# The sliding-window layer and the second feed-forward trunk in one block, with the output projection accumulated in PSUM per attention unit

### Which function is being tuned?

```python
z = h @ o_w_in[li]                       # 1024 -> 1536: q 1024, k 256, v 256
q, k, v = ...
q = partial_rope(q, pos)
k = partial_rope(k, pos)
s = jnp.einsum('nbqkgd,nbskd->nbkgqs', qb, kk).astype(f32) * SWA_SCALE
s = jnp.where(mask[None, :, None, None], s, NEG)
p = sink_softmax(s, sink).astype(v.dtype)
o = jnp.einsum('nbkgqs,nbskd->nbqkgd', p, vv)
mix = o @ o_w_out[li]                    # 1024 -> 1024
x = x + mix
h = rmsnorm(x, norm_ffn[layer])
g = h @ w_gate ; u = h @ w_up            # 1024 -> 2816 each
out = (jax.nn.gelu(conv(g)) * u) @ w_down
x = x + out
```

### What does the change do?

The sliding layer's four engine programs become functions that the trunk's block calls first, so both run in one block. The output projection's weights get a buffer of their own (`wo`, 4 MB, loaded in four parts among the input slabs), and after each attention unit its two feature groups are multiplied into eight accumulators that share PSUM banks 4, 5 and 1; each bank is zeroed once by a product with a zero matrix. The order of projection tiles changes, two tiles are rotated by one set of VectorE instructions, the few single columns go in two passes instead of one, and copies out of the turned tiles and of the values move to ScalarE.

```diff
-                        for m in range(KD):
-                            i = s_out + m // per_out
+                        if final:
+                            before["tensor"](pe)
+                        for m in range(0 if final else KD):
+                            i = s_out + m
...
+                                if final and 2 * f + e in (3, 4, 5):
+                                    pe.wait_ge(acc_read, (3, 6, KD)[2 * f + e - 3])
...
-                                    for m in (KD - 2, KD - 1):
+                                    for m in range(0 if final else KD - 2, KD):
                                         sum_part(pe, i0, sq0, m, sq[:, m, :], n)
...
-                                dve.wait_ge(tiles.empty["D"], tiles.rank[t_out + m] + 1)
+                                xs = xv[:, m, :]
+                                dve.wait_ge(acc_full, m // 3 + 1)
+                                V.tensor_tensor(xs, xs, acc(m), ALU.add).then_inc(acc_read, 1)
+                                dve.wait_ge(acc_read, m + 1)
                                 gained(m, g_ffn)
...
+        acc = lambda m: bank[:, (4, 5, 1)[m // 3], m % 3 * L1:(m % 3 + 1) * L1]
+        acc_bank = lambda g: bank[:, (4, 5, 1)[g], 0:3 * L1]
...
-            m_of = [(q + 8) % 12 for q in range(12)]
+            m_of = (8, 9, 0, 1, 10, 11, 2, 3, 4, 5, 6, 7)
...
+                def turn(j):
+                    pe.wait_ge(pr1, j + 1)
+                    if j == 0:
                         pe.wait_ge(v_read, 1)
...
+                    if j in (1, 2):
+                        pe.wait_ge(few_dve, 3 * j - 2)
+                    if j == 3:
+                        pe.wait_ge(o1, 3)
+                        pe.wait_ge(few_read, 2)
...
+                def few_scores(p):
+                    pe.wait_ge(few_q, p + 1)
+                    pe.wait_ge(o1, p + 1)
+                    if p:
+                        pe.wait_ge(few_read, 1)
...
+                def out_part(j):
+                    pe.wait_ge(wo_in, 32 * (j + 1))
+                    pe.wait_ge(o1, j + 1)
+                    pe.wait_ge(few_read, j // 2 + 1)
+                    if j == 0:
+                        pe.wait_ge(z_out, 12)
+                    for m in range(KD):
+                        if j == 0 and m == 6:
+                            pe.wait_ge(ex1, 3)
+                        if j == 0 and m % 3 == 0:
+                            MM(acc_bank(m // 3), zero_r[:, :], id_r[:, 0:1].broadcast_to((P, 3 * L1)), start=True, stop=False)
+                        for k in range(2):
+                            mm = MM(acc(m), wo[:, j, m, k, :], mix1[:, 2 * j + k, :], start=False, stop=j == 3 and k == 1 and m in (2, 5, 7))
+                        if j == 3 and m in (2, 5, 7):
+                            mm.then_inc(acc_full, 1)
+
+                tile(0)
+                sum_part(pe, late_sum[0], late_sum[1], KD - 1, sq_last[:, :], L)
+                tile(1)
+                tile(2)
+                tile(3)
+                tile(4)
+                scores(0)
+                tile(5)
+                tile(6)
+                v_turns()
+                tile(7)
+                turn(0)
+                tile(8)
+                scores(1)
+                values(0)
+                tile(9)
+                few_scores(0)
+                tile(10)
+                turn(1)
+                tile(11)
+                values(1)
+                scores(2)
+                few_turn(0)
+                scores(3)
+                few_values(0)
+                few_scores(1)
+                out_part(0)
+                turn(2)
+                out_part(1)
+                values(2)
+                few_turn(1)
+                few_values(1)
+                turn(3)
+                out_part(2)
+                values(3)
+                out_part(3)
...
+                maximum(2)
+                few_turned(0)
+                normalise(2)
+                maximum(3)
+                few_outputs(0)
+                few_maximum(1)
+                normalise(3)
+                few_divide(1)
+                few_turned(1)
+                few_outputs(1)
```

More of the change, by code:

```diff
@@ L203, in build @@
         bank = outer.enter_context(nc.psum_tensor("ps_bank", [P, 8, 512], F32))
-        tiles = Tiles(bank, 6, sem, "tile")
+        first_tiles = Tiles(bank, 6, sem, "tile")
+        last_tiles = Tiles(bank, 6, sem, "last_tile", "DU", (0, 2, 3, 4, 5, 1))
+        tiles = first_tiles
         q_tiles = Tiles(bank[:, 4:6, :], 2, sem, "query_tile", "A")
@@ L232, in build @@
         add_ffn(0)
-        s_in1 = stream.add([A["o_w_in"][i].rearrange("p s k m -> p (s k m)") for i in range(6)])
-        s_out1 = stream.add([A["o_w_out"][i].rearrange("p s k m -> p (s k m)") for i in range(4)])
+        s_in1 = stream.add([A["o_w_in"][i].rearrange("p s k m -> p (s k m)") for i in (0, 2, 1, 3, 4, 5)])
         add_ffn(1)
@@ L1604, in sum_part, with trunk @@
                 mm.then_inc(sum_done, 1)
-        def trunk(layer, ctx_name, xv, n, mask, kout, src, s_out, per_out, s_next, final):
+        def trunk(layer, ctx_name, xv, n, mask, kout, s_out, s_next, before):
+            final = before is not None
             s = n - 2
@@ L1630, in trunk @@
                 gs = sb("gate_tail", [P, KF, 3])
-                t_out = tiles.take("D" * KD)
+                tiles = last_tiles if final else first_tiles
+                t_out = None if final else tiles.take("D" * KD)
                 t_gu = tiles.take("DU" * KF)
@@ L1657, in _ @@
                         sp.dma_start(past[:, :, :], A["f_past"][layer]).then_inc(small_in, 16)
-                        if layer == 0:
+                        if final:
+                            before["sync"](sp)
+                        else:
                             sp.dma_start(x[:, :, :], A["x"][:, :, PRE:NX].rearrange("k p t -> p k t")).then_inc(x_res_in, 16)
-                        stream.load(sp, s_out + SLOTS, s_next + SLOTS)
+                        stream.load(sp, s_gu[1] if final else s_out + SLOTS, s_next + SLOTS)
                         sp.wait_ge(a_done, f0 + KF)
@@ L1830, in _ @@
                             dve.wait_ge(x_res_in, 16)
+                        else:
+                            before["vector"](dve)
                         for m in range(KD):
@@ L2249, in build, with sliding_sync, out_weights @@
-        trunk(1, "trunk1", x[:, :, Q1:L], L1, hmask[:, Q1:L], KD, lambda k: mix1[:, k, :], s_out1, 2, len(stream.src), True)
+            def sliding_sync(sp):
+                def out_weights(j):
+                    for s in range(2):
+                        sp.dma_start(wo[:, j, s:KD:2].rearrange("p i k m -> p i (k m)"),
+                                     A["o_w_out"][:, :, s, 2 * j:2 * j + 2, :].rearrange("i p k m -> p i (k m)")).then_inc(wo_in, 16)
+                sp.dma_start(rots[:, :, :], A["rot_swa"]).then_inc(swa_in, 16)
+                for dst, src in ((sinks[:, :], "sinks"), (sinkx[:, :], "sink_few"), (maskx[:, :], "swa_mask_few"), (maskf[:, :], "swa_mask"),
+                                 (kx[:, :, P:2 * P], "swa_kT"), (vc[:, :], "swa_v")):
+                    sp.dma_start(dst, A[src]).then_inc(swa_in, 16)
+                out_weights(0)
+                stream.load(sp, s_in1 + SLOTS, s_in1 + SLOTS + 1)
+                out_weights(1)
+                stream.load(sp, s_in1 + SLOTS + 1, s_in1 + SLOTS + 2)
+                out_weights(2)
+                stream.load(sp, s_in1 + SLOTS + 2, s_in1 + 6)
+                out_weights(3)
+                sp.wait_ge(turned_in, 4)
+                store(sp, O["kT"].rearrange("c p t -> p c t"), z_k[:, :, HALO:SAMPLE + 1])
+                store(sp, O["vT"].rearrange("c p t -> p c t"), z_v[:, :, HALO:SAMPLE + 1])
@@ new lines, in sliding_scalar, with tile_out, v_tokens, exponential @@
+            def sliding_scalar(act):
+                def tile_out(q):
+                    m = m_of[q]
+                    n = L if m >= 8 else L1
+                    dst = z_v[:, m - 10, :] if m >= 10 else z_k[:, m - 8, :] if m >= 8 else z_q[:, m, :]
+                    act.wait_ge(z_full, q + 1)
+                    nc.scalar.copy(dst, bank[:, 4 + q % 2, 0:n]).then_inc(z_out, 1)
+                def v_tokens():
+                    act.wait_ge(vt_done, 1)
+                    nc.scalar.copy(vn.rearrange("p b d -> p (b d)"), bank[:, 6, :])
+                    nc.scalar.copy(vx[:, :], bank[0:4, SUMS, 0:KVH * HD]).then_inc(v_read, 1)
+                def exponential(j, heads):
+                    if heads[0] == 0:
+                        act.wait_ge(mx1, j + 1)
+                        if j >= 2:
+                            act.wait_ge(t1_done, 2 * (j - 2) + 2)
+                    for a in heads:
+                        nc.scalar.activation(prob[:, j % 2, a, :], bank[:, 2 * (j % 2) + a // 2, (a % 2) * 2 * P:(a % 2 + 1) * 2 * P],
```

(141 more changed lines are left out.)

409 lines of the change are left out of this document (99 added, 310 removed).

### What does the profiler show before the change?

How to read it: one execution, slowest core, us unless ns; L and a number is a source line. 1 busy time by engine, 2 the same in 40 slices (tenths; PEclk the granted TensorE clock), 3 DMA queues, 4 the chain that set the end, 5 groups by cost and what they waited for, 6 DMA issues and landing times. The chain is left out here.

```text
span 935.2 us, 15487 instructions; the slowest of 8 cores (925.2 to 935.2 us)
## 1 busy us (share of the span) xinstructions
PE 866.9 (93%) x6285; PEld 751.8 (80%) x6285; DVE 552.3 (59%) x1088; ACT 364.0 (39%) x689; POOL 257.1 (27%) x181
## 2 busy tenths in 40 slices
PE   5979999999999999999969899999999978999994
PEld 5968888776676676576769899999999857999994
DVE  4535578488768877770274699998332682444301
ACT  5747426733223333325455555555332141322100
POOL 0328800445231001110045355555652000000000
PEclk9989997999999999999979999999999988999997
DMA  9653353212122012221155445554655632788784
GB/s 238 162 143 88 88 153 128 70 57 69 45 58 79 24 46 90 91 91 41 62 182 183 158 151 180 180 182 135 191 168 173 166 117 93 273 292 294 251 269 89
DMA packets 40423, 129.73 MB, mean 139 GB/s; under 512 B 9608, under 2 KB 19964, under 8 KB 32832
## 3 DMA queue, kind: packets, MB, share of 16 engines
q1 hardware_dynamic: 34464, 110.91, 37.8%
q0 software_dynamic: 5888, 17.83, 6.6%
HBM read 126.96 MB, written 1.09 MB: 137 GB/s over the span
## 5 line engine op out<-in xcount | busy, mean ns | idle before, releaser
L177 POOL TENSOR_TENSOR sb_trunk_weights_lo<-sb_stream_raw,sb_trunk_weights_hi 128x1024 fp32r<-128x1024 f32 (+2 forms) x46 | 116.2, 2528 | 106.7 <-ACT sb_trunk_weights_hi L170 106.7
L1090 PE MATMUL ps_bank<-sb_queries,sb_s_powers 98*128 98x260 f32 (+3 forms) x512 | 136.7, 384 | 9.0 <-ACT sb_s_powers L1237 3.8
L1090 PEld LDWEIGHTS ps_bank<-sb_queries,sb_s_powers 98*128 98x128 f32 (+1 forms) x512 | 88.5, 189 | 42.3 <-issue 15.2
L186 PE MATMUL ps_bank<-sb_trunk_h_hi,sb_trunk_weights_lo 128*128 128x262 f32 x352 | 101.1, 287 | 2.8 <-DVE sb_trunk_h_lo L1815 2.8
L170 ACT CAST sb_trunk_weights_hi<-sb_stream_raw 128x2048 fp32r<-128x2048 f32 (+2 forms) x46 | 75.7, 1648 | 71.4 <-PE ps_bank L188 67.6
L187 PE MATMUL ps_bank<-sb_trunk_h_hi,sb_trunk_weights_hi 128*128 128x262 f32 x352 | 100.3, 285 | 0.0
L188 PE MATMUL ps_bank<-sb_trunk_h_lo,sb_trunk_weights_hi 128*128 128x262 f32 x352 | 100.0, 284 | 0.0
L314 POOL DMA_INDIRECT sb_stream_raw<-cache_T,sb_page_rows x64 | 68.5, 1070 | 76.4 <-PE ps_bank L1017 60.6
L1275 ACT ACTIVATE sb_max_T<-ps_bank 128x260 f32<-128x260 f32 (+2 forms) x128 | 46.9, 373 | 90.6 <-PE ps_bank L1090 66.1
L1138 PE MATMUL ps_bank<-sb_max_T,sb_u_tokens 128*128 128x260 f32 (+2 forms) x256 | 75.8, 380 | 4.5 <-ACT sb_max_T L1275 2.8
L1716 PE MATMUL ps_bank<-sb_x_times_gains,sb_stream_raw 128*128 128x132 f32 x704 | 79.5, 275 | 0.0
(11 more groups left out here) (425 smaller groups left out, 1941.3 us busy)
## 6 DMA issues: line engine op xcount, KB each, us to landing
sb_stream_raw<-f_w_gu SPq DMA_DIRECT2D x44, 1024.0 KB, 5.0
sb_stream_raw<-f_w_down SPq DMA_DIRECT2D x32, 704.0 KB, 4.6
sb_stream_raw<-e_w_out SPq DMA_DIRECT2D x8, 768.0 KB, 5.5
sb_stream_raw<-o_w_in SPq DMA_DIRECT2D x6, 1024.0 KB, 5.0
sb_stream_raw<-o_w_out SPq DMA_DIRECT2D x4, 1024.0 KB, 6.2
sb_x_chunk<-x SPq DMA_DIRECT2D x6, 512.0 KB
sb_s_turns<-w_uq SPq DMA_DIRECT2D x4, 576.0 KB, 9.8
sb_e_w_in_u<-e_w_in SPq DMA_DIRECT2D x3, 512.0 KB, 10.4
```

The lines of the kernel that those rows point to most:

```text
L177: where.tensor_tensor(self.lo[:, n % self.RING, cols], self.stream.raw[:, n % SLOTS, cols], self.hi[:, n % self.RING, cols].bitcast(F32), ...
L186: self.nc.tensor.matmul(out, lo, x_hi, start=start, stop=False)
L1090: mm = MM(out[:, c0:LT], kaug[0:rows, hh, kb * P:(kb + 1) * P], qaug[0:rows, h, c0:LT], start=True, stop=kb <= 5)
```

### How fast was the old version?

| what | us |
|---|---|
| time before, median of 3 runs | 976.21 (953.8 to 988.98) |
| span of the profiled execution, slowest core | 935.2 |
| spans of the 8 cores | 925.2 to 935.2 |
| TensorE busy | 866.9 (93%) |
| VectorE busy | 552.3 (59%) |
| ScalarE busy | 364.0 (39%) |
| last projection tile of the sliding layer to first product of the output projection | about 755 to 780.6 |
| start of the output projection after | 780.62 |

### Faster or slower?

Slower: a run takes 2.3% more time than it did.

| kernel | time, us | ratio to the kernel before, 95% interval |
|---|---|---|
| before, first set (5 runs) | median 976.21 (953.8 to 988.98) | 1 |
| changed, first set (5 runs) | median 977.38 (976.94 to 998.33) | 1.0228 [1.0189, 1.0267] |
| changed, second set, a first known chip (13 runs) | median 941.3, before 938.76 | 1.0019 [0.9988, 1.0051] |
| changed, third set, a second known chip (12 runs) | median 939.44, before 937.88 | 1.0020 [1.0002, 1.0038] |

A forecast was written before the change was run, and what follows sets the result against it. TensorE, fed by a chain, was taken to set the time; up to 11.5 us off less 8.5 us given back was summed as about 3 to 5 us faster, 972 us; predicted 971 us, range 948 to 984.

The forecast's parts named there:

- waits of 9.0 us in all that the output projection can fill: Sliding layer's attention stage: TensorE waits 4.8, 1.7, 1.0, 0.6 and 0.9 us; the projection's 64 products could fill them.
- the second pass over the few single columns: Attention stage: the 32-row group's second score pass waits for VectorE, estimated at 4 us of TensorE idle.
- the last output copy: End of the attention stage: a copy no longer hidden, about 1 us more.
- its sentence on the other side, with 984 us: VectorE, serial with every tile and pass, stalls TensorE in projection tiles and the clock falls; 0.04 for over 2% slower.
- Sums that are complete only at the end: After the last attention unit: eight additions and eight gain products of 0.29 us each no longer hide, 2 to 3 us more.
- Clock lost to the waits of the stage: TensorE from 755 to 785 us, busy 22.0 us at clock 0.77: half of about 5 us could come off.
- Zeroing products and extra transposes: Added TensorE work in the changed attention stage, costing about 1 us.
- Weight traffic: Weight loads in the attention stage: should not matter, as the queue is idle through most of it.

### Why was the prediction wrong?

The forecast was 3 to 5 us faster, 971 us in all, with 0.90 for a change within 2%. The first set of five runs of each kernel gave a ratio of 1.0228 [1.0189, 1.0267]. Two different things stand between the two, and only one is a matter of the kernel. That the measured median of 977.38 us lies within the stated 948 to 984 us owes nothing to the mechanism: the range was made wide by the scatter of the kernel before.

**The main cause of the measured 2.3% is TensorE's granted clock, and not work that the change added.** In the profiled execution of 975.2 us, core 3 ran from about 130 to 290 us and again from about 750 to 910 us at a clock of 0.81 or less, whereas in the profiled execution of the kernel before it had 1.00 outside short dips. Core 3's mean clock was 0.919, and the slowest core of each of the other four runs of the changed kernel had 0.886 to 0.919 too; the kernel before had 0.969 to 0.976 in its profile. In one of those runs, of 977.38 us, four cores of the changed kernel had no such stretch: they took 924.0 to 933.4 us, where the kernel before had taken 925.2 to 935.2 us.

In the second of core 3's two stretches the first gate to the first down product took 96.3 us on core 3, and 83.2 us on core 4 of the same execution at full clock. From its first projection product to its end core 3 needed 238.3 us, cores 4 to 7, which ran at full clock there, on average 215.2 us, and the eight cores of the kernel before 214.5 us: 23 us for that one stretch. It reached that product at 736.9 us, against 719.1 us for the same core in the profile of the kernel before: 18 us for the first one. The two add up to the 40 us between the spans of 975.2 and 935.2 us. One such stretch is as large as the whole measured difference (about 22 us between 954 to 957 us and 977 us).

The ratio sets the two fastest runs of the kernel before against the three fastest of the changed one; the other three of before (976.21, 977.75 and 988.98 us) are as slow as those of the changed kernel. The clocks of the cores in the timed runs of before are not on record for this set, so that its 954 to 957 us are runs with one such stretch less is inferred from their times. The Trainium skill, page TensorE: Matmul & The Clock Gate, section Seeing it yourself, describes a peak-current limiter at 13/16 of the clock, 0.8125, and this trace's 0.81 agrees with that level.

That the change does not carry the 2.3% with it is shown by two more sets of the same kernel on two chips, 1.0019 [0.9988, 1.0051] and 1.0020 [1.0002, 1.0038]; the kernel before against itself gave 0.9983 [0.9959, 1.0008], so the 0.2% is hardly to be told from nothing. In these later sets 4 of 25 runs of the changed kernel were above 960 us, and 9 of 70 of the kernel before (16% and 13%). What stays open is whether under the conditions of the first set the changed kernel draws one stretch more than the kernel before: there its five runs gave at least 976.94 us and two of the five of before 953.8 and 956.85 us, and no later set had such levels to count. The chance of 0.90 for within 2% took it for granted that both kernels would be timed at the same clock; the three unlike times of before (953.8, 976.21 and 988.98 us) had already shown that they lie on levels, and a few runs can miss the lower ones. That is the step that failed for the measured ratio.

**For the work, the step that failed is the term "waits of 9.0 us in all that the output projection can fill".** From the first projection product to the first gate product TensorE stood idle for 9.0 us before and 9.9 us after, mean of the eight cores, in profiles without a long stretch at 0.81. Point by point:

- Waits filled, up to 9.0 us: they were filled, but 9.1 us of others came on core 0. The forecast counted about 4 us for the second pass over the few single columns and about 1 us for the last output copy. The second pass cost 4.5 us and the last copy 0.5 us, so these terms were sized about rightly. Missing was the wait of 2.9 us for unit 1's normalised probabilities between the projection tiles, and on four of the eight cores one of 0.5 to 1.9 us for a tile that VectorE had not rotated yet. The forecast had VectorE stall TensorE there only in its sentence on the other side, with 984 us; of that sentence the stall came, but the clock did not fall with it. With that one turn moved behind the last tile the wait was 1.1 us, and the kernel took 937.59 us instead of 939.44 us (0.9986 against 1.0020 of the kernel before, with intervals that overlap).
- Interleaving the projection does pay: with its four parts behind the last unit the kernel took 947.91 us against 941.3 us. What ate most of the gain is the order on VectorE. TensorE waited 4.5 us for VectorE's copies of the outputs of the first pass over the few columns. With nothing but these copies moved ahead of a normalisation and a maximum, that wait was 0.4 us and the kernel took 934.52 us against 939.44 us, and 0.9971 [0.9947, 0.9996] of the kernel before. VectorE had been idle for 1.8 us just where the copies belong.
- Sums that are complete only at the end, forecast 2 to 3 us: the part from the first gate product to the first down product took 82.9 us against 80.1 us, 2.8 us more. By the trace half is the first gate tile, paced by VectorE's gain products (3.35 against 1.97 us), half are sums of squares that moved behind it (1.96 against 0.61 us) and left the stage in turn, so that the stage's own gain of 1 to 2 us holds 1.35 us that was merely moved.
- Clock lost to the waits of the stage, half of it expected back, 2.5 us: on core 0 the busy time times the missing clock was 17.47 x 0.03 + 14.34 x 0.16 + 19.12 x 0.15 = 5.7 us before and 14.21 x 0.18 = 2.6 us after, so 3.1 us came back. Over the eight cores 5.6 us became 4.2 us in one profile and 3.1 us in another, so 1.4 to 2.5 us came back, a quarter to not quite a half.
- Zeroing products and extra transposes, forecast 1 us: the three zeroing products alone took 1.5 us, which is more. Weight traffic cost nothing that matters: in the changed kernel's profile of the second set only core 4 waited for weights of the input projection, 0.8 us, and none for those of the output projection. In that of the third set cores 3, 5 and 7 waited 0.9 to 2.0 us for weights of the input projection, but about so much the less for unit 1's probabilities: all their idle time in the stage was 9.0 to 10.4 us, against 9.9 us for the mean of all cores.

Put together: the forecast's own terms, 11.5 us gained and 8 to 9 us given back, make 2.5 to 3.5 us, so the upper end of its 3 to 5 us stands on no term. Take the 3 us, less 2.9 us for the wait that was missed, less some 1.7 us of four waits of 0.3 to 0.5 us each, of which 1 us was counted, and it is 0.6 us slower. The ratios of the two later sets are 1.8 and 1.9 us slower, with about 3 and 2 us of uncertainty either way. The tail behind the last product was 11.2 to 11.7 us instead of 12.3 to 13.6 us in the profiles; no run isolates why.

### What carries over to other kernels?

Work moved into a wait is worth the wait only if the new order asks nothing later of the engine that made it wait: here TensorE idled 9.0 us before and 9.9 us after, and one VectorE call in the wrong place was worth 4 to 5 us. For every product that the new order places, look up what the engine behind its semaphore does just before it, in that engine's own order. And before a ratio is believed, take more than five runs of each kernel, and hold the granted clock and the count of products per stretch of every core against one another: on a kernel that fills TensorE on all cores, one stretch at a lower clock is as large as most changes to be judged.

### What did the runs show of the hardware?

The granted clock knew a level of 0.81 besides 1.00 and the dips to half. In the changed kernel's first profile it came on two neighbouring cores (4 and 5, 2 and 3, 6 and 7, later 2 and 3 again and 0 and 1) within a few microseconds of each other and held for about 160 us, then ended although TensorE stayed about as busy; only that of cores 0 and 1, from about 805 us, ran into the end of the kernel. Core 6 of that profile, in stretches:

```profile
160.00:180.00 20.00, 19.84 (x144) 15.03 (x143) 9.72 (x17) 14.91 (x9) 8.02 (x9) 0.85 0.24 62
...
300.00:320.00 20.00, 19.97 (x124) 13.26 (x123) 15.32 (x28) 5.29 (x15) 2.04 (x2) 0.81 0.19 57
320.00:340.00 20.00, 18.70 (x94) 11.32 (x93) 15.45 (x25) 8.48 (x18) 0.94 (x1) 0.97 0.11 35
```

In that execution cores 4 and 5 were at 0.81 from 80 to 140 us while cores 6 and 7 of their die ran at 1.00 there. The same section of the Trainium skill has the limiter take the whole die once a third core runs dense products, and hold while the load lasts. This trace does not agree on either: pairs of cores had it at different times, and it ended under load. Two other runs come nearer to it: of the second set the run of 1061.31 us had cores 4 to 7 at mean clocks of 0.798 to 0.802 while cores 0 to 3 had 0.975 to 0.980, as a whole die at that level from start to end would have; in the run of 1056.76 us cores 6 and 7 had 0.803 and 0.804. And in the changed kernel's profiles of the second and third set all eight cores ran as densely at mean clocks of 0.972 to 0.978, which leaves no room for such a stretch. What starts one is not shown by any run here.
